# Ones beside the values: one product of 128 weight columns for numerators and denominators

## What was changed

The values are stored as 64 values of the first head, 64 ones, 64 values of the second head. The window of 128 columns that starts at the first head gives [values | ones], the one that starts at the ones gives [ones | values]. So a head's key block takes one product of 128 weight columns where it took two of 64. The first head's numerators land on partitions 0 to 63 and its denominators on 64 to 127, for the second head the other way round; the quotient therefore works on half-partition operands: two `Ln` and two multiplications for each 512 tokens where there was one each, and 1/den is held in `st_t`. The values are now 1.5 times as wide, and blocks 10 to 15 lie in `t12_t`. Two memsets for each batch entry write the ones.

```diff
@@ -407,6 +409,7 @@
                 run(vv[2 * tt:2 * tt + 2])
         else:
             run(self.qk(b, 0) + self.v(b, 0), bg, 2)
+        add("vones", b)
         mods = [unit("mod", it) for it in range(8, 24)] if b == 0 else []
         folds = self.fold() if b == 0 else []
         fills = []
...
@@ -804,6 +806,17 @@
     def chunk(self, t, kk, tt):
 
         return self.at(t[:], kk * 1024 + tt * 512, [[1, 512]])
+
+    def weighted(self, hp, e, q, half):
+
+        return self.at(self.T1[:], hp * 4096 + e * 2048 + q * 512, [[1, 512]], 64 * half, 64)
+
+    def values(self, kb, n, *dims, o=0):
+
+        assert kb >= VSPLIT or kb + n <= VSPLIT
+        if kb < VSPLIT:
+            return self.t3(kb * 384 + o, *dims)
+        return self.at(self.t12b, (kb - VSPLIT) * 384 + o, dims)
 
     def exps(self, e, pr, rel, *dims):
         if e == 0:
...
@@ -940,13 +953,11 @@
                 keys = [(gb, pr, j * 256)]
                 if gb % nb > 0:
                     keys.insert(0, (gb - 1, pr - 1, 384) if j == 0 else (gb - 1, pr, 128))
-                for den in range(2):
-                    for i, (kb, kp, rel) in enumerate(keys):
-                        for e in range(2):
-                            lhsT = M.ones_t[:] if den else M.t3(kb * 256 + (2 * hp + e) * 64, [1, 64])
-                            col = den * 256 + j * 128
-                            ins = nc.tensor.matmul(M.psum[bk][64 * e:64 * e + 64, col:col + 128], lhsT,
-                                                   M.exps(e, kp, rel, [1, 128]), start=i == 0, stop=i == len(keys) - 1)
+                for e in range(2):
+                    col = e * 256 + j * 128
+                    ins = product(M.psum[bk][:, col:col + 128],
+                                  [(M.values(kb, 1, [1, 128], o=hp * 192 + e * 64), M.exps(e, kp, rel, [1, 128]))
+                                   for kb, kp, rel in keys])
             ins.then_inc(sem["pv_mm"], 1)
         elif k == "pi":
             _, b, hf, pg, gi = u
...
@@ -1090,7 +1101,10 @@
                 nc.scalar.copy(dst, src).then_inc(sem["qk_a"], 1)
         elif k == "v" and plan.side[u] == "a":
             act.wait_ge("v_mm", at["v_mm", u])
-            nc.scalar.copy(M.t3(u[3] * 512, [1, 512]), M.psum[plan.bank[u]][:, :]).then_inc(sem["v_a"], 1)
+            if u[2] == 0 and 2 * u[3] >= VSPLIT:
+                stage_free(act, at, u[1])
+            nc.scalar.copy(M.values(2 * u[3], 2, [192, 4], [128, 2], [1, 64]),
+                           M.ps(plan.bank[u], 0, [128, 4], [64, 2], [1, 64])).then_inc(sem["v_a"], 1)
         elif k == "exp":
             _, b, ph, pr, e = u
             act.wait_ge("biased", at["biased", (("sc", b, ph, pr), e)])
...
@@ -1110,11 +1124,15 @@
                            M.ps(plan.bank[u], 0, [256, 2], [1, 256])).then_inc(sem["pv_a"], 1)
         elif k == "nln":
             _, b, hp, q = u
-            den = M.t1(hp * 4096 + 2048 + q * 512, [1, 512])
             act.wait_ge("pv_d", at["pv_d", ("pv", b, 4 + hp, 7)])
-            fn(den, den, AF.Ln).then_inc(sem["den_ln"], 1)
+            if (hp, q) >= (0, 2):
+                act.wait_ge("nmul", at["nmul", ("nmul", b, hp if q > 1 else hp - 1, (q + 2) % 4)])
+            inv = M.st_t[:, q % 2, :]
+            for e in range(2):
+                ins = fn(M.st_t[64 * e:64 * e + 64, q % 2, :], M.weighted(hp, e, q, 1 - e), AF.Ln)
+            ins.then_inc(sem["den_ln"], 1)
             act.wait_ge("den_ln", at["den_ln", u])
-            fn(den, den, AF.Exp, scale=-1.0).then_inc(sem["den_exp"], 1)
+            fn(inv, inv, AF.Exp, scale=-1.0).then_inc(sem["den_exp"], 1)
         elif k == "pi":
             _, b, hf, pg, gi = u
             if plan.side[u] == "a":
...
@@ -1230,10 +1248,18 @@
     return M.t2(o + 32 * tt, [128, 16], [1, 32]), M.ps(bank, 0, [1, 16], [16, 32])
 
 
+def stage_free(lane, at, b):
+
+    if b == 0:
+        lane.wait_ge("hmod_a", at["hmod_a", ("hmod", 3, 6)])
+        lane.wait_ge("hmod_d", at["hmod_d", ("hmod", 3, 7)])
+    else:
+        lane.wait_ge("stat_mm", at["stat_mm", ((b - 1, 1, 2, 1), KC - 1)])
+
+
 def vector_program(nc, dve, plan, M):
     at, sem, v = plan.at, dve.sem, nc.vector
     v.memset(M.onesm[:], 1.0 / D).then_inc(sem["ones"], 1)
-    v.memset(M.ones_t[:], 1.0).then_inc(sem["ones"], 1)
     v.memset(M.eps_t[:], LN_EPS / (ALPHA * ALPHA)).then_inc(sem["ones"], 1)
     for u in plan.units:
         k = u[0]
...
@@ -1271,6 +1297,11 @@
             dve.wait_ge(f"dx{m % 2}", 32 + 16 * (m // 2 + 1))
             v.tensor_scalar(M.hT[:, m, tt * 512:(tt + 1) * 512], M.at(M.T3f, (m % 2) * 2048 + tt * 512, [[1, 512]]),
                             M.A1[:, m, b:b + 1], M.modT[:, m, b:b + 1], ALU.mult, ALU.add).then_inc(sem["ecv"], 1)
+        elif k == "vones":
+            b = u[1]
+            stage_free(dve, at, b)
+            v.memset(M.values(0, VSPLIT, [192, 2 * VSPLIT], [1, 64], o=64), 1.0)
+            v.memset(M.values(VSPLIT, 16 - VSPLIT, [192, 2 * (16 - VSPLIT)], [1, 64], o=64), 1.0).then_inc(sem["vones"], 1)
         elif k == "qk" and plan.side[u] == "d":
             dve.wait_ge("qk_mm", at["qk_mm", u])
             dst, src = qk_places(plan, M, u)
...
@@ -1280,7 +1311,10 @@
                 v.tensor_copy(dst, src).then_inc(sem["qk_d"], 1)
         elif k == "v" and plan.side[u] == "d":
             dve.wait_ge("v_mm", at["v_mm", u])
-            v.tensor_copy(M.t3(u[3] * 512, [1, 512]), M.psum[plan.bank[u]][:, :]).then_inc(sem["v_d"], 1)
+            if u[2] == 0 and 2 * u[3] >= VSPLIT:
+                stage_free(dve, at, u[1])
+            v.tensor_copy(M.values(2 * u[3], 2, [192, 4], [128, 2], [1, 64]),
+                          M.ps(plan.bank[u], 0, [128, 4], [64, 2], [1, 64])).then_inc(sem["v_d"], 1)
         elif k == "sc":
             _, b, ph, pr = u
             dve.wait_ge("c1", 64)
...
@@ -1318,10 +1352,11 @@
                 v.tensor_tensor(dst, src, dst, ALU.add).then_inc(sem["pv_d"], 1)
         elif k == "nmul":
             _, b, hp, q = u
-            o = hp * 4096 + q * 512
             dve.wait_ge("den_exp", at["den_exp", ("nln", b, hp, q)])
-            v.tensor_tensor(M.attT[:, hp, q * 512:(q + 1) * 512], M.t1(o, [1, 512]), M.t1(o + 2048, [1, 512]),
-                            ALU.mult).then_inc(sem["nmul"], 1)
+            for e in range(2):
+                ins = v.tensor_tensor(M.attT[64 * e:64 * e + 64, hp, q * 512:(q + 1) * 512], M.weighted(hp, e, q, e),
+                                      M.st_t[64 * e:64 * e + 64, q % 2, :], ALU.mult)
+            ins.then_inc(sem["nmul"], 1)
         elif k == "pi" and plan.side[u] == "d":
             _, b, hf, pg, gi = u
             dve.wait_ge("pi_mm", at["pi_mm", u])
```

More of the change, by code:

```diff
@@ L33 @@
 NPT = 8
+VSPLIT = 10
 X_AFTER = (("ada", 1), ("ada", 3), ("qk", 0, 0), ("v", 0, 0))
@@ L477, in __init__ @@
                 self.tell(u, "mod_mm", "mod_out")
-            elif k in ("a1", "hmod_a", "pgprep", "exp", "nmul", "cen", "x1", "ecv", "h2"):
+            elif k in ("a1", "hmod_a", "pgprep", "exp", "nmul", "cen", "x1", "ecv", "h2", "vones"):
                 self.tell(u, k)
@@ L702 @@
 den_ln den_exp nmul pi_mm pi_a pi_d kept bd_mm bd_a bd_d edge pgprep fold_mm fold_out ga_mm gb_mm at_mm bp_mm sig_a sig_b
-gated merged wo_mm y1 st_copy st_square pair_copy pair_square stat_mm mean_out mean_sq var var_ln rstd cen scaled h2 x1
+vones gated merged wo_mm y1 st_copy st_square pair_copy pair_square stat_mm mean_out mean_sq var var_ln rstd cen scaled h2 x1
 fg_mm fu_mm silu dn_mm y2 fin ecv""".split()
@@ L745, in __init__ @@
         self.onesm = sb("onesm", [P, P], BF16)
-        self.ones_t = sb("ones_t", [P, 64], BF16)
         self.cT_t = sb("cT_t", [P, KC, NB], F32)
@@ L934, in tensor_program @@
                 pe.wait_ge(signal, v)
-            pe.wait_ge("ones", 3)
+            pe.wait_ge("vones", at["vones", ("vones", b)])
             pe.wait_ge("exp", at["exp", ("exp", b, ph, pr, 1)])
@@ L1023, in tensor_program @@
             _, key, m, slot, w = u
-            pe.wait_ge("ones", 3)
+            pe.wait_ge("ones", 2)
             for j, (what, made) in enumerate((("mean", "st_copy"), ("square", "st_square"))):
@@ L1179, in scalar_program @@
             var = M.st_t[:, 0, 0:w]
-            act.wait_ge("ones", 3)
+            act.wait_ge("ones", 2)
             act.wait_ge("var", at["var", key])
```

## The program it belongs to

```
scores = einsum(q, k) / 8 + alibi bias            # blocks of 128 queries x 128 or 256 keys
p      = exp(scores)                              # the kernel leaves the maximum out
num    = sum over the 3 groups of  p @ v          # per head slot: 4 slots of 64 values
den    = sum over the 3 groups of  p @ ones
att    = num / den                                # as num * exp(-ln(den))
```

## The kernel as it stood

| | |
|---|---|
| time, median of 3 runs | 1969.46 us (1969.37 to 1969.66) |
| profiled execution, its own time | 1968.73 us |
| span in the profile, slowest core | 1967.7 us |
| PE / DVE / ACT / POOL busy | 96% / 45% / 40% / 7% |
| share of the chain that ended last: PE | 89% |
| PE share at L872 (all large products) | 84% |
| PE share at L948 (`pv`) | 2% |

### One profiled run, no edit

The page is one execution under the profiler, slowest core; times in us unless marked ns, Lnnn a source line. Parts: engine busy times, 40 slices in busy tenths (PEclk is TensorE's granted clock), DMA queues, the critical chain, the costliest instruction groups (busy, mean ns, idle before and its releaser), DMA issues.

```text
span 1967.7 us, 32889 instructions; the slowest of 8 cores (1965.3 to 1967.7 us)
## 1 busy us (share of the span) xinstructions
PE 1898.1 (96%) x11824; PEld 987.5 (50%) x11824; DVE 881.0 (45%) x1446; ACT 796.2 (40%) x1395; POOL 139.8 (7%) x268
## 2 busy tenths in 40 slices
PE   0999999999999999999999999999999999999996
PEld 0666754444446544444455676444444564444444
DVE  0446553552324635525256656355231364552326
ACT  0565442651016427410267545256101642651036
POOL 1101000000000000000000000000000000001000
PEclk9999999999999999999999999999999999999999
DMA  9987563444444576456543125544444457449402
GB/s 185 232 129 124 103 138 67 75 73 72 81 77 85 119 161 118 79 123 153 86 103 70 23 46 118 96 67 66 82 80 72 81 121 174 76 66 152 72 1 86
DMA packets 60108, 193.44 MB, mean 98 GB/s; under 512 B 6960, under 2 KB 9008, under 8 KB 58672
## 3 DMA queue, kind: packets, MB, share of 16 engines
q0 software_dynamic: 38016, 136.20, 41.8%
q1 hardware_dynamic: 21936, 55.14, 9.3%
HBM read 300.24 MB, written 18.87 MB: 162 GB/s over the span
## 4 chain that ended last, share of the span: by engine, by line
PE 89%; DMA 4%; ACT 3%; issue 2%; DVE 2%; POOL 0%; DVEq 0%; ACTq 0%; SPq 0%; POOLq 0%
PE ps L872 84%; PE ps L948 2%; DMA T<-xT 1%; DMA wring<-w_qk 1%; PE ps L926 1%; DMA wring<-w_ada 1%; PE ps L1036 1%; PE ps L1028 1%; PE ps L972 1%; DVE T L1394 1%; DMA wfold<-u_t 1%; DVE T L1373 0%; DVE T L1405 0%; ACT L1182 0%; ACT L1210 0%
## 5 line engine op out<-in xcount | busy, mean ns | idle before, releaser
L872 PE MATMUL ps<-T,wring 128*128 128x512 bf16 (+1 forms) x5056 | 1100.2, 376 | 3.7 <-DVE T L1411 2.5
L872 PEld LDWEIGHTS ps<-T,wring 128*128 128x128 bf16 x5056 | 492.3, 98 | 592.8 <-issue 18.1
L872 PE MATMUL ps<-hT,wring 128*128 128x512 bf16 x1792 | 408.0, 380 | 15.4 <-ACT hT L1082 14.0
L1210 ACT ACTIVATE sg_t<-ps 128x512 f32<-128x512 f32 x176 | 103.6, 596 | 528.7 <-PE ps L872 528.6
L1411 DVE TENSOR_TENSOR T<-ps,sg_t 128x512 bf16<-128x512 f32 x176 | 121.0, 691 | 410.6 <-PE ps L872 366.3
L872 PEld LDWEIGHTS ps<-hT,wring 128*128 128x128 bf16 x1792 | 171.8, 98 | 220.5 <-issue 22.8
L1421 DVE SCALAR_TENSOR_TENSOR T<-ps,GA,T 128x512 f32<-128x512 f32 (+1 forms) x200 | 145.8, 729 | 153.4 <-PE ps L872 153.4
L872 PE MATMUL ps<-wring,hT 128*128 128x256 bf16 x1792 | 203.3, 274 | 0.8 <-DVE T L1344 0.4
L872 PEld LDWEIGHTS ps<-wring,hT 128*128 128x128 bf16 x1792 | 181.3, 107 | 22.2 <-issue 2.3
L1148 ACT ACTIVATE sg_t<-ps 128x512 f32<-128x512 f32 x128 | 74.9, 595 | 193.8 <-PE ps L872 193.7
L1099 ACT ACTIVATE T<-T 128x256 bf16<-128x256 f32 (+1 forms) x232 | 102.9, 476 | 67.6 <-DVE T L1294 67.5
(11 more groups left out here) (108 smaller groups left out, 1186.3 us busy)
## 6 DMA issues: line engine op xcount, KB each, us to landing
wring<-w_gate POOLq DMA_DIRECT2D x40, 512.0 KB, 6.7
wring<-w_up POOLq DMA_DIRECT2D x40, 512.0 KB, 7.4
T<-xT SPq DMA_DIRECT2D x32, 512.0 KB, 14.7
wring<-w_down POOLq DMA_DIRECT2D x32, 512.0 KB, 7.8
T<-xT SPq DMA_DIRECT2D x14, 1024.0 KB, 12.8
outT<-T SPq DMA_DIRECT2D x56, 256.0 KB, 4.1
wring<-w_ada POOLq DMA_DIRECT2D x24, 512.0 KB, 13.8
wring<-w_pi POOLq DMA_DIRECT2D x16, 512.0 KB, 6.2
```

Source lines behind the costliest of these rows:

```text
L872: ins = nc.tensor.matmul(out, lhsT, rhs, start=first and i == 0, stop=final and i == len(pairs) - 1)
L1210: fn(M.sg_t[:, plan.gate_slot[key], :], M.psum[plan.bank[key, "g"]][:, :], AF.Silu).then_inc(sem["silu"], 1)
```

## Expected

The prediction took TensorE, busy 96% of the span, to bound the kernel. It summed 1969.5 - 6 (change of shape) + 1 (new waits) = 1964.5 us, range 1960.5 to 1969.5.

## Timing with the edit

About level: a run takes 0.3% more time than it did.

| | before | after |
|---|---|---|
| time, median | 1969.46 us | 1976.1 us |
| ratio, after to before (95% interval) | | 1.003 (1.0018 to 1.0041) |
| profiled execution, span | 1967.7 us | 1975.1 us |
| DVE / ACT busy, us | 881.0 / 796.2 | 896.8 / 807.2 |
| weight loads on TensorE | 11824 | 11224 |

The change makes the kernel slower, by about 6 us. VectorE and ScalarE gained 16 and 11 us of work.

A forecast was written before the change was run, and what follows sets the result against it.

The forecast's parts named there:

- Half the products gain nothing by themselves: TensorE in attention: 600 instead of 1200 `pv` products on each core; two 64-column pairs or two full products take equal time.
- the strongest way to a slower kernel: `pv` weight loads not hidden: 70 ns a product instead of 56, costing 8 us, ending at 1973 us; chance of slower 0.09.
- The change of shape: TensorE around `pv`: 0.10 us lost before the scores plus 0.02 for a slower first pair, 48 visits, 6 us less.
- The pace of 0.112: Start of scores: 32 x 0.112 us from 74.89 gives 78.47; scores start at 78.48, so no gap after full-width products.
- Extra work on ScalarE and VectorE costs 1 us: Memsets, `Ln` and multiplications, 11 us in all; little VectorE room where attention gives way to gates: 1 us new TensorE waits.

The follow-up runs named there:

- the products alone: The whole change, but ones written by GpSimd and one Ln and one multiplication per quotient unit (second head's quotient left out), against the kernel before: 1967.38 us, ratio 0.9985.

## Looking back

### Why the prediction was wrong

The main cause of the outcome: the extra work that the new layout needs on VectorE and ScalarE stalls TensorE at three places, for about 9 us in all, against about 3 us that the products bring. The whole change is 5.9 us slower than the kernel before (1976.1 us). With the second head's quotient operations left out, so that there is one `Ln` and one multiplication for each 512 tokens as before, it is 0.2 us slower (1970.51 us); with the ones written by GpSimd instead of VectorE 3.0 us slower (1972.97); with both 3.0 us faster (1967.38, where the kernel before took 1970.24 on the same chip). The old kernel with nothing but this extra work added is 10.2 us slower (1981.48).

- *Half the products gain nothing by themselves.* Right. A pair of products of 64 weight columns took 0.056 us side by side, a full one takes 0.056 us too (15 steps in 0.84 us). The Trainium skill, TensorE: Matmul & The Clock Gate, section "Wait — 56ns, not 53.3ns?", gives 56 ns from one product of 128 moving columns to the next; the trace agrees. So the strongest way to a slower kernel that was named, full products at 70 ns, did not happen.
- *The change of shape costs 0.12 us a visit (a run of `pv` products between other work), 48 x 0.12 = 6 us.* The size for a visit was right: 0.12 us, from 4.60 to 4.48 us in a stretch of 32 large products and one visit. The place was wrong. The prediction said that the gap of 0.10 us before the scores would go, since scores after full products begin with no gap. They do not: in the row that was read, 32 large products start at 74.89, 0.109 us apart, so the next start was due at 78.38; the scores began at 78.48. The pace of 0.112 that had been put in was taken from a stretch that itself had such a gap in it. What went is the gap of 0.09 us at the entry, between large products and `pv`, for which nothing was charged. That 0.12 us came out all the same is luck: one gap was taken for another of nearly the same size. The Trainium skill, TensorEngine Tiling (Array Packing), section "Key Properties", says that a change of tiling mode drains TensorE. The trace agrees: full products to full products have no gap now, while from full products to half-row or half-column ones there is one of 0.09 us.
- *How much of it reaches the end.* In two stretches with 19 and 18 visits and no new waits the gain was 2.0 and 1.9 us, 0.10 to 0.11 a visit. The other 11 visits lie where attention starts and ends: with the products alone those stages got 0.1 us shorter at most, on cores with a full clock too. TensorE waits for VectorE at the ends, in the kernel before too (2.6 us at the first one, core 3). So with the products alone the kernel was 3.0 us faster, not 6; of the 3.9 us gained in the two stretches about 1 went to the clock.
- *Extra work on ScalarE and VectorE costs 1 us.* This is the step that failed. It put 1 us where about 8.6 are lost. The extra work costs 2.0 us where the second entry's attention starts (memsets of 1.12 and 0.70 us, in front of the bias additions for which the score banks wait) and 3.0 and 3.6 us at the two ends of attention, by the run that takes the doubled operations out. On cores with a full clock each end lasts 3.1 us longer with the whole change; on core 3 TensorE's new waits at the second end are 1.24, 0.83 and 1.33 us, all for VectorE. The prediction saw that VectorE has little room there, yet charged the two ends by a guess. The old trace had it: 0.68 us more for each multiplication, three of which fall in the 8 us before the first product of the gates, and the last of those ended at 1205.47 us for a product that began at 1205.74, with 0.27 us to spare (the two rows stand at the end of this part). The memsets got no time of their own at all.
- *The clock* was not in the prediction. From 230 to 280 us the granted clock was below 1.00 on 1 of 8 cores before and on 7 of 8 after (0.97 on two, 0.93 on five), because it stood at half, 1.2 instead of 2.4 GHz, for one or two short parts of that stretch. What it costs can be read from cores that run the same program in the same execution: in the kernel before, the end of the first entry's attention is 1.5 us longer on the one core with the lower clock than on the seven others; with the products alone it is 1.2 to 1.7 us longer on six cores and not longer on the two with a full clock. With the whole change the one core with a full clock loses 3.1 us there, the others 4.3 to 5.9.

What stays open is why the lower clock comes on more cores with the full-width products, without waits added: on 6 of 8 at that place with the products alone, on 1 of 8 before. It is not one execution's chance alone: over all executions that the ratios use, the mean granted clock of the cores over the whole kernel is 0.9970 for the kernel before (23 executions) and 0.9960 with the products alone (8). The runs do not show what brings it about, and it comes without full-width products too: with the extra work alone it is lower on all eight cores from 1170 to 1200 us.

The two rows on the slack, from the timeline of the kernel before:

```profile
1204.79 0.68 DVE L1323 TENSOR_TENSOR attT<-T 128x512 bf16<-128x512 f32 x1
...
1205.74 0.59 PE L872 MATMUL ps<-attT,watt 128*128 128x512 bf16 x2
```

### What to carry to other kernels

Before a layout is changed so that one engine does fewer instructions, list what the other engines do more of, and put each piece at its place in their queues: what stands right behind it, and who waits for that. A mean busy share of 45% says nothing there. In a stretch where TensorE soon needs what that engine makes, take each addition in front of its operands at full price, 0.7 us for 0.7 us, until the trace shows slack; and price a halved operand by its row length, not by its partitions. When stages of two kernels are compared, compare cores with the same granted clock: here losses of 3.1 to 5.9 us at the ends of attention turn out to be 3.1 us of waits everywhere, and the rest belongs to the clock.

### What the runs showed of the hardware

- Two products of 64 weight columns for different halves of the PSUM partitions start 28 ns apart; one of 128 weight columns takes 56 ns, the same time for the same work. Joining them saved 0.12 us a visit, 0.09 of it at the switch from full to half-column products.
- A VectorE or ScalarE operation on 64 partitions takes what one on 128 takes: 1.38 us for two multiplications of 512 columns on 64 partitions and 0.68 for one on 128, 1.27 us for two `Ln` and 0.63 for one.
- The granted clock fell to half (1.2 GHz) on a core whose TensorE was busy for 47 of 50 us, with no wait over 1 us in it; in the 9.7 us before the fall it was busy for 8.10, and on core 0, which kept the full clock, for 8.23. The core that fell needed 1.5 us more for the stage. The kernel before, core 3, from 230 to 280 us, then from 240 to 243 us, and core 0 from 240 to 243 us:

```profile
230.00:280.00 50.00, 47.18 (x454) 32.86 (x452) 34.33 (x67) 26.61 (x49) 1.58 (x3) 0.97 0.40 94
240.00:243.00 3.00, 3.00 (x15) 2.08 (x16) 3.00 (x6) 1.23 (x3) 0.00 (x0) 0.50 0.02 5
240.00:243.00 3.00, 2.81 (x28) 2.40 (x28) 2.92 (x5) 1.43 (x3) 0.00 (x0) 1.00 0.13 29
```
